# Smaller pieces for eight transfers between HBM tensors

## The diff under test

The eight transfers get a limit of 1024 for the last dimension of a piece: the adds had 8192, the copies had no argument of their own. Buffers, waits and order stay.

```diff
             def add_to(k, src):
-                pool.dma_start(sums[k], src, accum_op=ALU.add, max_dma_last_dim=8192).then_inc(sums_added, 16)
+                pool.dma_start(sums[k], src, accum_op=ALU.add, max_dma_last_dim=1024).then_inc(sums_added, 16)
 
             for k, src in enumerate((up2[0:DCV], gate2[0:DCV], gate2[0:DCV], gate2[DCV:D])):
-                pool.dma_start(sums[k], src).then_inc(sums_copied, 16)
+                pool.dma_start(sums[k], src, max_dma_last_dim=1024).then_inc(sums_copied, 16)
```

## What the kernel has to compute

```python
def half_ffn(x, g, w_gate, w_up, w_down):
    h = rmsnorm(x, g)
    return x + 0.5 * ((jax.nn.silu(h @ w_gate) * (h @ w_up)) @ w_down)

xp = half_ffn(xp, norm_ffn1, ffn1_w_gate, ffn1_w_up, ffn1_w_down)
xp = xp + mixer_prompt(rmsnorm(xp, norm_mix), ...)[0]
xp = half_ffn(xp, norm_ffn2, ffn2_w_gate, ffn2_w_up, ffn2_w_down)   # D_MODEL 1024, D_FF 2816
# the sample rows go the same way
```

## Baseline

| what | value |
|---|---|
| median of 3 runs | 1416.95 us |
| the profiled execution | 1417.68 us, span 1415.9 us |
| TensorE matmul busy | 1343.7 us (95%) |
| GpSimd busy | 396.9 us (28%) |
| all DMA | 215.45 MB, 138071 packets |
| first copy issued | 107.2 us |
| adds issued | 289.9, 290.6, 371.5 and 495.0 us |
| first load of a summed block | 991.5 us |

### Its profile

The page is one execution under the profiler, slowest core; times in us unless marked ns, Lnnn a source line. Parts: engine busy times, 40 slices in busy tenths (PEclk is TensorE's granted clock), DMA queues, the critical chain, the costliest instruction groups (busy, mean ns, idle before and its releaser), DMA issues.

```text
span 1415.9 us, 26772 instructions
## 1 busy us (share of the span) xinstructions
PE 1343.7 (95%) x11340; PEld 1285.0 (91%) x11340; DVE 735.6 (52%) x1125; ACT 555.7 (39%) x864; POOL 396.9 (28%) x225
## 2 busy tenths in 40 slices
PE   6999979998799999999989999999989999999997
PEld 5999979997799999999965569999989999999997
DVE  4777234231023437854757752333687746664765
ACT  5777422220222223212367754332645414432431
POOL 4330244450534435444124435444200000000000
PEclk9999989999899999999999999999999999999998
DMA  8539953389762396324453433323445534553511
GB/s 295 213 118 342 329 177 96 99 193 223 195 172 89 96 238 216 93 86 123 140 175 120 179 124 102 90 89 104 134 135 172 160 115 137 177 164 90 171 53 61
DMA packets 138071, 215.45 MB, mean 152 GB/s; under 512 B 5926, under 2 KB 129546, under 8 KB 132420
## 3 DMA queue, kind: packets, MB, share of 16 engines
q1 hardware_dynamic: 131852, 134.48, 30.6%
q0 software_dynamic: 5904, 79.69, 19.0%
q10 hardware_dynamic: 232, 0.09, 0.0%
HBM read 210.49 MB, written 54.09 MB: 187 GB/s over the span
## 4 chain that ended last, share of the span: by engine, by line
PE 50%; issue 25%; POOL 10%; DVE 6%; ACT 4%; DMA 3%; SPq 0%; POOLq 0%; ACTq 0%; DVEq 0%
PE bank L2085 22%; PE bank L2432 11%; POOL wlo L741 8%; PE bank L2454 7%; PE bank L1947 3%; PE bank L2022 3%; DVE wlo L1811 1%; DMA w<-w_cmpv 1%; DMA raw<-w_mix_in 1%; PE bank L2211 1%; POOL sm L833 1%; PE bank L2238 1%; ACT whi L1196 1%; ACT sm L1077 1%; DVE h2f L1915 1%
## 5 line engine op out<-in xcount | busy, mean ns | idle before, releaser
L741 POOL TENSOR_TENSOR wlo<-raw,whi 128x1024 fp32r<-128x1024 f32 (+3 forms) x121 | 295.7, 2448 | 455.0 <-ACT whi L889 454.6
L889 ACT ACTIVATE whi<-raw 128x1024 fp32r<-128x1024 f32 (+3 forms) x122 | 127.0, 1045 | 418.2 <-PE bank L2085 311.3
L2085 PE MATMUL bank<-xh,whi 128*128 128x260 f32 x1312 | 267.1, 285 | 8.0 <-POOL wlo L741 7.4
L2085 PE MATMUL bank<-xh,wlo 128*128 128x260 f32 x1312 | 265.8, 284 | 0.0
L2085 PE MATMUL bank<-xl,whi 128*128 128x260 f32 x1312 | 265.6, 284 | 0.0
L2085 PEld LDWEIGHTS bank<-xh,whi 128*128 128x128 f32 x1312 | 204.2, 190 | 8.9 <-issue 7.8
L2085 PEld LDWEIGHTS bank<-xh,wlo 128*128 128x128 f32 x1312 | 203.8, 190 | 0.0
L2085 PEld LDWEIGHTS bank<-xl,whi 128*128 128x128 f32 x1312 | 203.6, 190 | 0.0
L1811 DVE TENSOR_TENSOR wlo<-raw,whi 128x1024 fp32r<-128x1024 f32 (+1 forms) x101 | 120.3, 1198 | 28.6 <-ACT whi L1196 28.6
L1196 ACT ACTIVATE whi<-raw 128x1024 fp32r<-128x1024 f32 (+1 forms) x101 | 102.0, 1035 | 82.9 <-PE bank L2454 61.6
L1379 DVE TENSOR_TENSOR tmp<-bank,rr 128x520 f32<-128x520 f32 x44 | 30.8, 700 | 142.8 <-PE bank L2085 142.8
(11 more groups left out here) (421 smaller groups left out, 2988.6 us busy)
## 6 DMA issues: line engine op xcount, KB each, us to landing
raw<-weight_sum SPq DMA_DIRECT2D x44, 512.0 KB, 3.9
raw<-w_mix_in SPq DMA_DIRECT2D x17, 1024.0 KB, 5.1
weight_sum<-ffn_w_up POOLq DMA_DIRECT2D x3, 5632.0 KB, 35.7
weight_sum<-ffn_w_gate POOLq DMA_DIRECT2D x3, 5632.0 KB, 58.1
raw<-ffn_w_gate SPq DMA_DIRECT2D x11, 1024.0 KB, 5.4
raw<-ffn_w_up SPq DMA_DIRECT2D x11, 1024.0 KB, 5.4
weight_sum<-weight_sum POOLq DMA_DIRECT2D x2, 5632.0 KB, 34.7
raw<-ffn_w_gate SPq DMA_DIRECT2D x22, 512.0 KB, 3.9
```

Source lines behind the costliest of these rows:

```text
L741: pool.tensor_tensor(tile(wlo, w, k, u), raw_tile(u), tile(whi, w, k, u).bitcast(F32), ALU.subtract)\
L889: act.activation(dst, src, ACT.Copy).then_inc(hi_done, 1)
L2085: ins = pe.matmul(acc(g)[:, h, :], w[:, u % WS, c, :], x[:, h * HT:(h + 1) * HT], start=(c == 0 and n == 0), stop=(c == k - 1 and n == 2))
```

## On the chip

Slower: a run takes 0.67% more time than it did.

| kernel | median us | runs |
|---|---|---|
| before, on the same chip | 1415.17 | 5 (1414.41 to 1418.07) |
| changed | 1425.68 | 5 (1421.84 to 1428.13) |

The ratio is 1.0067 (95% interval 1.0047 to 1.0088): the change makes the kernel slower by about 0.7%, outside the range that was forecast. The spans of the two profiled executions, 1415.9 and 1426.3 us, differ by 10.4 us.

What follows compares the result with a forecast made beforehand. The prediction took TensorE to bound the first SwiGLU except for 31 us (10.4 + 8.0 + 12.9) of stalls on late weight loads; it counted 26 as won, 1417 - 26 = 1391 us, range 1381 to 1423 us.

Steps and rivals of the forecast that it cites:

- What bounds the stretch: First SwiGLU: TensorE bounds it except in three stretches where weight loads come late, 10.4 + 8.0 + 12.9 = 31 us.
- How the engines are shared: DMA engines alternate queues piece by piece; a load gets about a ninth beside 8 KB pieces, about half beside 1 KB.
- That the adds go out as before: GpSimd's adds in the first SwiGLU: issue stays 1.08 us each; slower adds holding later splits give back a few microseconds.
- The way to the other side: Adds' issue grows eightfold or full queue holds GpSimd; TensorE lacks splits, 50 us replaces the stalls, 1436 us; slower 0.16.
- The copies' share of the gain: 180 to 215 us: TensorE 88 matmuls short, 10.4 us; with 1 KB pieces the loads keep up.

## Looking back

### Why the forecast of 1391 us was wrong

**What bounds the stretch: right.** The forecast read 31 us of stalls of TensorE in the first SwiGLU, made by weight loads that come late beside the copies and adds. With every transfer placed so that none is held, the kernel took 1387.1 us beside 1417.96 for the kernel before: 30.9 us.

**How the engines are shared: right.** The forecast took it that loads and bulk transfers alternate packet by packet. Beside 8 KB adds the two queues moved 736 and 734 packets, beside 1 KB adds 2323 and 2325, and the loads' rate went from 25 to 118 GB/s. With adds of 1 KB issued so far apart that none was held, TensorE ran 335 and 336 matmuls in the two 40 us stretches after 290 us, against 270 and 228 before.

**That the adds go out as before: the step that failed.** The sum of the forecast counted 26 of the 31 us as won and put nothing in it for GpSimd's issue of the transfers, as if the adds went out one right behind the other as before (1.08 us each); a longer or held issue stood only as the way to the other side. With 1 KB pieces the second add, issued right behind the first, was held for 32.14 us, until the first had landed, and GpSimd made no split from 290.60 to 328.46 us; TensorE waited 24.0 us for one (10.0 before) and ran 166 matmuls from 290 to 330 us in place of 270. This hold is the main cause of the measured outcome (1425.68 us beside 1415.17, ratio 1.0067): it put another stall where the loads' stall had been. From 290 to 370 us 42 matmuls more are missing than before, 5.0 us. The proof is that the same pieces without the hold gained: adds of 1 KB issued 8 or more units apart took 1400.02 us (8 KB in that order 1405.0), beside 1417.05 for the kernel before. Adds of 2 KB, back to back in the old order and not held, took 1400.08 us, beside 1417.96. A wait of 32.66 us put into the kernel with 8 KB pieces left a hole of the same size (175 matmuls from 290 to 330 us).

**The way to the other side: named, but mis-sized.** The forecast did name a full queue that holds GpSimd, at 1436 us, with a stall of 50 us in place of the 31. The stalls from 290 to 370 us measured 25.9 us (674 - 456 = 218 matmuls) where there had been 20.9: of the 37.9 us without a split TensorE waited 24.0, since it had units split ahead to work on. It gave this way 0.16 as slower; nothing in the trace before could price it, since no transfer was held there.

**The copies' share of the gain: wrong.** The forecast counted on the 10.4 us lost from 180 to 215 us. With the change the loads issued at 163 and 168 us landed 25.0 and 31.5 us later, where they had taken 24.3 and 22.5, and TensorE ran 206 matmuls in place of 207. The loads did get a larger share (0.38 MB in place of 0.04 from 173 to 178 us), but the copies were in flight longer, until about 198 us in place of 183. The copies' small pieces alone gave 1416.52 us, ratio 0.9996. The hold of the third copy is not the reason either: with the copies' limit at 2048, packets of 4096 bytes and none held, TensorE ran 195 matmuls in this stretch (a single run). That stall goes when the last two copies are issued later (293 matmuls in 35 us), and then the size of their packets does not matter: 1386.75 us with packets of 45056 bytes, 1387.1 us with the limit of 1024. The forecast had also taken the copies' pieces for 8 KB; the trace before has 128 packets of 45056 bytes for each.

**A cost that the forecast left out: the last add's flight.** An add that gives the loads their share lands later: the fourth took 64.9 us in place of 35.1, and was still in flight when the mixer's first weights were loaded. ScalarE waited 16.82 us for them in place of 9.96, and TensorE lost 31 matmuls (256 against 287 from 575 to 610 us), 3.7 us. With that add issued later the stretch was whole again (288), and the kernel took 1423.17 us, beside 1416.45 for the kernel before in those runs.

The sum: 5.0 us more stall with the hold than without and 3.7 us for the last add make 8.7 of the 10.4 us by which the spans of the two profiled executions differ. The same two places lose when only the adds' pieces are cut smaller (1427.02 us): 446 matmuls from 290 to 370 us and 257 from 575 to 610 us. From 140 to 215 us 7 more matmuls are missing, 0.8 us, but this is not put down to the change: the changed kernel's execution was 0.65 us behind already at the first copy (107.84 beside 107.19 us), and kernels with the copies as before ran between 195 and 207 matmuls from 180 to 215 us.

### What to carry to other kernels

Smaller pieces do give a load beside a bulk transfer its share of the DMA engines, but here they also got the next transfer held in the queue that issues them, and with it the engine; look at which engine issues, what else it has to do, and whether a second transfer goes out before the first has landed. Place bulk transfers apart before cutting them, and take the largest piece that still feeds the loads (here 2 KB: 76 GB/s, nothing held). A transfer that shares fairly also lands later, so look at what starts at its new end.

### What the runs showed of the hardware that was not expected

- GpSimd's queue takes only so much work. Two adds of 2 KB pieces (2816 recorded packets each) went out together, the second of two with 1 KB (5632 each) waited 32 us; two copies with a limit of 1024 went out, the third waited 40.7 us, until the second had landed (109.87 + 42.3 = 152.2 us, issue at 152.62), while four with 2048 went out at once. What the queue counts, and why the third copy waited past the landing of the first at 133 us, stays open.
- The issue's own time grows with the number of pieces, but far less than in proportion: 1.1 us for an add at 8192, 1.5 at 4096, 2.2 at 2048, 3.7 at 1024.
- From the issue of an add to its first packet a little over 4 us pass, with 8 KB and with 1 KB pieces (371.54 to about 375.8 us before, 326.46 to about 330.9 us after); the third copy with a limit of 1024, issued into a queue just emptied, took 2.7 us (152.62 to about 155.3 us). The Trainium skill, page "DMA: Bandwidth & Descriptors", section "Latency and other measured facts", gives about 1 us to the first byte for this kind of queue; the trace differs, and the measurement decides.
- An add alone on the engines is only a little slower in 1 KB pieces: about 199 GB/s (4.97 MB from 300 to 325 us after), where 8 KB pieces moved about 215 (2.36 MB from 377 to 388 us before). The share of 16 engines was 1.24 and 1.03 there, so a share above 1 is no sign of more bytes.
